# Moving the 32 two-column matmuls of the samples' cached values in between the tiles of the next projection unit

**Profile.** One profiled execution on the slowest core, in us unless ns is written; L12 is line 12 of the kernel. 1 busy time (PEld: TensorE's weight loads), 2 busy tenths in 40 slices (PEclk: granted clock), 3 DMA queues, 4 the chain that ended last, 5 costly groups with the idle time before them and its releaser, 6 DMA issues. The chain is left out here.

```text
span 2642.5 us, 52849 instructions
## 1 busy us (share of the span) xinstructions
PE 2579.8 (98%) x20868; PEld 2539.4 (96%) x20868; DVE 1733.2 (66%) x2126; ACT 908.0 (34%) x1224; POOL 362.8 (14%) x387
## 2 busy tenths in 40 slices
PE   6999999999999998999999999999999999999998
PEld 6999999999999998999999999999999999999998
DVE  6556656665667698998988888888533322466332
ACT  3233323333333234444444444444332211232221
POOL 5201101111110260000000000000000000142001
PEclk8999999999999998999999999999999999999999
DMA  5734333333334343444544544444565543233331
GB/s 147 215 98 116 103 104 96 103 100 101 114 100 129 107 132 96 139 128 126 145 127 111 155 132 111 138 131 129 189 215 169 166 143 114 79 93 96 108 107 56
DMA packets 482064, 328.31 MB, mean 124 GB/s; under 512 B 19398, under 2 KB 458218, under 8 KB 480968
## 3 DMA queue, kind: packets, MB, share of 16 engines
q1 hardware_dynamic: 449296, 248.38, 33.4%
q0 software_dynamic: 28960, 75.33, 8.7%
q10 hardware_dynamic: 3744, 3.74, 0.5%
HBM read 286.80 MB, written 44.91 MB: 126 GB/s over the span
## 5 line engine op out<-in xcount | busy, mean ns | idle before, releaser
L1230 DVE TENSOR_TENSOR wlo<-wraw,whi 128x1024 fp32r<-128x1024 f32 (+1 forms) x276 | 334.5, 1212 | 511.5 <-ACT whi L891 511.2
L891 ACT ACTIVATE whi<-wraw 128x1024 fp32r<-128x1024 f32 (+1 forms) x276 | 285.2, 1033 | 805.0 <-PE acc L529 698.1
L745 PE MATMUL acc<-xb_hi,whi 128*128 128x260 f32 x1232 | 349.4, 284 | 10.6 <-DVE xb_lo L1557 10.6
L746 PE MATMUL acc<-xb_lo,whi 128*128 128x260 f32 x1232 | 349.6, 284 | 0.0
L745 PE MATMUL acc<-xa_hi,whi 128*128 128x260 f32 x1232 | 348.8, 283 | 0.6 <-DVE wlo L1509 0.6
L747 PE MATMUL acc<-xb_hi,wlo 128*128 128x260 f32 x1232 | 349.2, 283 | 0.0
L747 PE MATMUL acc<-xa_hi,wlo 128*128 128x260 f32 x1232 | 348.9, 283 | 0.0
L746 PE MATMUL acc<-xa_lo,whi 128*128 128x260 f32 x1232 | 348.8, 283 | 0.0
L525 PE MATMUL acc<-slots_a,whi 128*128 128x260 f32 x1536 | 321.8, 292 | 1.4 <-DVE slots_a L1238 1.2
L529 PE MATMUL acc<-slots_a,wlo 128*128 128x260 f32 x1536 | 315.7, 288 | 0.0
L527 PE MATMUL acc<-slots_a,whi 128*128 128x260 f32 x1536 | 314.0, 286 | 0.0
(11 more groups left out here) (298 smaller groups left out, 5181.5 us busy)
## 6 DMA issues: line engine op xcount, KB each, us to landing
wraw<-in_w_in SPq DMA_DIRECT2D x96, 512.0 KB, 4.0
blocks<-in_w_gate SPq DMA_DIRECT2D x88, 512.0 KB, 6.3
blocks<-in_w_up SPq DMA_DIRECT2D x88, 512.0 KB, 6.4
wraw<-in_w_down SPq DMA_DIRECT2D x48, 448.0 KB, 3.7
wraw<-in_w_out SPq DMA_DIRECT2D x32, 512.0 KB, 4.0
wraw<-in_w_ple_gate SPq DMA_DIRECT2D x32, 512.0 KB, 4.0
slots_b<-f_dram SPq DMA_DIRECT2D x28, 520.0 KB, 4.7
f_dram<-sig_t POOLq DMA_DIRECT2D x22, 520.0 KB, 3.3
```

What stands on the lines that cost most here:

```text
L745: mm(to, w_h, hi[:, n, X_OF[u], :], start=p == 0, stop=False)
L746: mm(to, w_h, lo[:, n, X_OF[u], :], start=False, stop=False)
L891: on(whi[:, u % HILO, 0:width], wraw[:, u % RAW, 0:width], ACT.Copy).then_inc(s_whi, 1)
L1230: V.tensor_tensor(wlo[:, u % HILO, 0:width], wraw[:, u % RAW, 0:width], whi[:, u % HILO, 0:width].bitcast(F32), ALU.subtract).then_inc(s_w ...
```

**Starting point.**

| what | value |
| --- | --- |
| time, median of 3 runs | 2640.67 us (2638.8 to 2643.58) |
| time of the profiled execution | 2644.02 us |
| span of the profile | 2642.5 us |
| TensorE busy (matmuls) | 2579.8 us, 98% |
| TensorE busy (weight loads, overlapping) | 2539.4 us, 96% |
| VectorE busy | 1733.2 us, 66% |
| ScalarE busy | 908.0 us, 34% |
| GpSimd busy | 362.8 us, 14% |
| mean granted TensorE clock | 0.982 of full |

**Computes.**

```python
def dilated_attention_sample(q, k_new, v_new, cache_k, cache_v, rel_bias):
    ...
    for d in DILATIONS:
        ...
        vg = jnp.where(from_cache, cache_v[:, ci], v_new[:, ni])
        ...
        e = jnp.exp(s - m[..., None])
        den = jnp.sum(e, axis=-1)
        o = jnp.einsum('bshj,bsjhd->bshd', e, vg.astype(jnp.float32)) / den[..., None]
        ...
    return merge_dilations(outs, maxes, dens)
```

**Patch.** TensorE no longer issues the 32 matmuls in one run after unit 8. It issues eight of them (two samples) ahead of each of the first four contraction tiles of unit 9, and of unit 10 of the output projection for the last pair. On VectorE the four small operations that finish the samples' result move from piece 8 to the end of piece 9. There the copy of the prompt's result, which waits for TensorE's piece 9, stands ahead of them in the program.

```diff
-            if g == 8:
+        def cached_values(a, n):
+
+            if n == 0:
                 pe.wait_ge(s_pc, a + 1)
                 pe.wait_ge(l_vc, 16 * a + 16)
-                for b in range(DEC):
+            if n < DEC // 2:
+                for b in (2 * n, 2 * n + 1):
                     for t in range(KCACHE):
                         done = mm(aux[:, BANK_D, 2 * b:2 * b + 2], kv[:, KCACHE * b + t, :],
                                   p_cols[:, t, 2 * b:2 * b + 2], start=t == 0, stop=t == KCACHE - 1)
-                done.then_inc(s_spv, 1)
+                if n == DEC // 2 - 1:
+                    done.then_inc(s_spv, 1)
...
                 unit(at, g, mixed, range(g % 2 * KU, (g % 2 + 1) * KU), n % 2, g % 2 == 0, g % 2 == 1,
                      (s_x, g * KU + 1) if a is None and g < 2 else None,
-                     transpose_later if a is None and g == 0 else None)
+                     transpose_later if a is None and g == 0 else
+                     (lambda n: cached_values(a, n)) if a is not None and g == 9 else None)
...
-            unit(at, i, mixed, range(KC), i % 2, True, True, (s_x, KT + 1) if i == 0 else None)
+            unit(at, i, mixed, range(KC), i % 2, True, True, (s_x, KT + 1) if i == 0 else None,
+                 (lambda n: cached_values(KA - 1, n)) if i == 10 else None)
...
-            if g == 8:
+            if g == 9:
                 dve.wait_ge(s_pc, a + 1)
                 V.tensor_tensor(out_s[:, :, :], qkv_s[:, 2, :].unsqueeze(2).broadcast_to([P, DEC, 2]),
                                 p_cols[:, KCACHE, :].rearrange("p (b e) -> p b e", b=DEC), ALU.mult).then_inc(s_out, 1)
```

**Estimate beforehand.** The prediction took TensorE as the bottleneck where the change acts and summed 20 us of waits plus 12 us of lost clock minus 13 us given back to +19 us, about 2659 us, range 2646 to 2673.

**After the run.** Run time went up by 0.6%.

The change made the kernel slower: 2657.05 us against 2640.78 us before (medians of 4 runs each; the 2640.67 us above is the median of the first three), a ratio of 1.006 with a 95% interval of 1.0048 to 1.0073. That is 16.3 us.

The account below looks back on a forecast made before the run.

Parts of the forecast that it names:

- The new wait: At the sums of the keys' squares, TensorE stands still for VectorE 2.8 us in each of 7 turns, 20 us in all.
- The clock given back: Behind the 32 two-column matmuls, groups of eight keep the clock: 1.7 us at each of eight places, 13 us.
- the groups neither save nor cost TensorE time of their own: At the two-column matmuls, 32 weight loads are exposed in either order, so spreading alone saves nothing.
- The clock lost to the pause: Behind TensorE's new pause the clock falls too, costing 1.7 us in each of 7 turns, 12 us.
- The other side: VectorE finishes the samples' result in time, TensorE does not stand still, all eight places keep the clock: 2627 us; faster: 0.05.
- the one in which the groups lose the clock: At the eight spread places the groups of eight lose the clock as well, so nothing is given back: 2672 us.
- the one in which the pause keeps the clock: Behind TensorE's new pauses the clock does not fall, so only the waits cost: 2647 us.

**Why the prediction was right in its outcome, and where its sizes were off.**

The forecast was 2659 us, slower by about 19 us, as 20 us of new waits plus 12 us of lost clock behind them minus 13 us of clock given back. Measured were 2657.05 us against 2640.78 us, 16.3 us slower. Direction and mechanism held; that the total came so close is in part luck, because the pauses were priced too low (20 us against 7 x 3.12 = 21.8 us) and the clock lost behind them too high (12 us against 7.8 us).

The main cause of the slowdown is that TensorE now stands still for 2.85 us in each of the seven turns, 19.9 us in all, ahead of the sums of the keys' squares. (A turn is one pass of the loop that projects a pair of heads; unit 9 is the weight block between whose tiles the two-column matmuls now stand.) These sums overwrite the PSUM bank that holds the samples' products, so they wait until VectorE has read it, and VectorE begins that only after a split (1.23 us) and the copy of the prompt's result (0.69 us), neither of which can start before unit 9 is through. Moving VectorE's four operations alone, with the matmuls left where they were, made the kernel 27.3 us slower with the same seven waits of 20.0 us in all. Moving the matmuls alone made it 12.6 us faster (2626.61 us) with no such wait.

**The new wait.** The forecast put it at 2.8 us in seven turns from the order of VectorE's program and the durations in the trace before; it measured 2.85 us. The whole cost of the pause to a turn is a little more, 3.12 us, by turns of 93.54 us with it and 90.42 us without pause or low clock. The Trainium skill, TensorE: Matmul & The Clock Gate, section "Architectural detail: the array is 16× 32×32, not 1× 128×128", says that VectorE is a strict first-in-first-out engine. The traces agree: the samples' operations, whose products were ready some 7 us earlier, ran behind the split and the copy, and with the copy put behind them the wait fell to 2.0 us and no further.

**The clock given back.** The forecast held that a run of 32 two-column matmuls costs the clock behind it and that groups of eight between full tiles keep it, 1.7 us at each of eight places. In the profiled execution of the changed kernel the clock stayed at 1.00 behind the groups at all eight places, and with the run undivided but moved inside unit 9 the gain was lost (2641.22 us against 2626.61 us for the groups). That the groups neither save nor cost TensorE time of their own also held: a turn takes 90.42 us with four groups, and 90.42 us with the run in the one turn where the clock held. The price of one low stretch (about 3.5 us at half the clock) was too high: 1.7 us was forecast, but turns with and without it differ by 1.53 us. The total came near 13 us all the same: 12.6 us measured for the matmuls' move alone. In the profiled execution of the kernel before, the last place had a low stretch of twice the length, which makes up for the high price; that is chance.

**The clock lost to the pause.** This is the step that was off: the forecast charged 1.7 us in all seven turns, 12 us, from one pause of 2.78 us in the trace of before that had a low stretch behind it. In the profiled execution five pauses of seven lost the clock, at about 1.55 us each (95.1 us a turn against 93.54 us), so 7.8 us. Two pauses of the same length kept it (granted clock 1.00 behind the first pause, 0.53 behind the second). The same page of the Trainium skill, section "What's actually happening", describes a clock with two levels that activity raises and that is low by default; the stretches at 1.00 and those down at 0.51 to 0.55 agree with the two levels, and behind the pauses the clock was at the low one five times of seven. The length of the pause alone doesn't decide what happens here; what makes one pause cost the clock and the next one not was not settled.

**The sum, from measured terms.** In the seven turns 7 x 3.12 us of pauses, plus 5 x 1.55 us of low clock behind them, minus 7 x 1.53 us given back make 18.9 us; the traces show 675.29 us after against 656.30 us before, 19.0 us. At the last pair's place, behind the seven turns, another 3.1 us are given back, two stretches of 1.53 us. That leaves 15.9 us, close to the 16.3 us between the medians. The two profiled executions differ by only 13.0 us, mostly because low stretches elsewhere, in code that the change does not touch, fell differently in them: behind the last pair's place the trace of before has two more of them, 3.1 us. The two parts of the change, measured apart, make 27.3 - 12.6 = 14.7 us, which leaves little for an effect that only both together have.

**The other side.** The way named for a faster kernel, that TensorE would not stand still and the clock would be kept, was put at 2627 us. It did not happen in the changed kernel, but it is what the matmuls' move alone does: 2626.61 us. Of the two other ways, the one in which the groups lose the clock (2672 us) fell, as all eight places kept it, and the one in which the pause keeps the clock (2647 us) held for two pauses of seven.

**What to carry to other kernels.**

When work moves to a later place, look for who reads its result and what stands ahead of that reader in its own queue: here a gain of 12.6 us in the matmuls' order turned into a loss of 16.3 us, because four operations of 0.2 us each were moved along with it, behind work that can't start in time. Keep the reader at the earlier place if its engine is idle there and its wait does no harm. Spreading runs of tiny matmuls between full ones can be worth it for the clock alone.

**What the runs showed of the hardware.**

A run of 32 two-column matmuls counts as a busy TensorE in the profile (3.40 of 3.40 us), yet the granted clock fell behind it at all eight places of the profiled execution of before, and at six of eight in each of the two other kernels that keep the run in one piece (with VectorE's operations alone moved, and with the run moved into unit 9). It never fell where groups of eight alternated with six full matmuls. A pause of 2.85 us cost the clock in five turns of seven with the matmuls in groups and in three of seven with the run undivided, one of 2.0 us in two of seven, each in one profiled execution. A low stretch of about 3.5 us costs a turn 1.52 to 1.56 us, behind a run as behind a pause, and some come twice as long.
